# Modulation pieces taken four together, one in each 32-column group of TensorE

### Which function is being tuned?

```python
silu_c = jax.nn.silu(c)                 # one row of 1024
silu_cc = jax.nn.silu(c_ctx)            # the row for the context tokens
for i in range(DEPTH):                  # DEPTH = 2
    mod = (silu_c @ ada_w[i] + ada_b[i])[:, None, :]    # ada_w[i]: 1024 x 6144
    mod_c = silu_cc @ ada_w[i] + ada_b[i]
    sh1, sc1, g1, sh2, sc2, g2 = jnp.split(mod, 6, axis=-1)
    ...
# layer 0, the stage that shares its time with them:
z = short_conv3(u @ in_w + in_b, conv_w, conv_b)        # in_w: 1024 x 3072
x0, x1, v = jnp.split(z, 3, axis=-1)
vg = (v * x1).astype(F32)
y = jnp.fft.irfft(jnp.fft.rfft(vg, n=n, axis=1) * jnp.fft.rfft(k, n=n, axis=0)[None], n=n, axis=1)[:, :L]
```

### Which lines change?

Pieces go through TensorE in fours: piece k of a four writes to partitions 32k and 32k+1 of one PSUM bank, so each has its own group of 32 columns of the array. Each iteration of the loop has one four (two pieces of layer 0 and two of layer 1), in its first channel step; VectorE no longer computes pieces. The last four pieces are one four as well, after the third round of the convolution. Bias loads, bias adds and stores go in fours.

```diff
-        mod_piece = [mod_t[64 * b:64 * b + 2, :] for b in range(2)]
+        mod_piece = [mod_t[32 * k:32 * k + 2, :] for k in range(4)]
+        mod_four = [psum[32 * k:32 * k + 2, 6, :] for k in range(4)]
+        FOUR = [f"ada{l}_{u}" for l in range(2) for u in range(2)]
...
-                    load(f"ada0_{u}", 4096, ada(0, 4 + 2 * i + u), i, k8, (S["ad_done"], 4 * i + 2 * u + 1))
-                    load(f"ada1_{u}", 4096, ada(1, 1 + 2 * i + u), i, k8)
+                    load(f"ada0_{u}", 4096, ada(0, 4 + 2 * i + u), i, k8, (S["ad_done"], 4 * i + u + 1))
+                    load(f"ada1_{u}", 4096, ada(1, 1 + 2 * i + u), i, k8, (S["ad_done"], 4 * i + u + 3))
             for k in range(4):
-                if k >= 2:
-
-                    sp.wait_ge(S["ad_done"], 19 + k)
                 load(f"ada_last{k}", 4096, ada(1, (0, 9, 10, 11)[k]), 0, k8)
-            sp.wait_ge(S["ad_done"], 23)
+            sp.wait_ge(S["ad_done"], 24)
...
+            def ada_four(names, i=0):
+
+                for name in names:
+                    wait_piece(pe, name, i)
+                w = [piece(name).rearrange("p (c n) -> p c n", c=DC) for name in names]
+                for c in range(DC):
+                    for k in range(4):
+                        m = mm(mod_four[k], scT[:, c, :], w[k][:, c, :], start=(c == 0), stop=(c == DC - 1))
+                m.then_inc(S["ad_done"], 4)
...
-                    ada_piece(f"ada0_{u}", 4 * i + 2 * u + 4, 0, i, False)
+                    if u == 0:
+                        pe.wait_ge(S["ad_ready"], 4 * i + 4)
+                        ada_four(FOUR, i)
...
-                    pe.wait_ge(S["ad_ready"], 4 * i + 2 * u + 4)
-                    pe.wait_ge(S["ip_pm"], 2 * m_ + 2)
-                    for s in range(2):
-                        m = mm(mod_psum[1][0], C(C_PICK + 2 * s, 2), ada_sums[u][:, s, :], start=(s == 0), stop=(s == 1))
-                    m.then_inc(S["ad_done"], 1)
...
                     conv_back(k - 1, (0, 1))
-                ada_piece(f"ada_last{k}", 20 + k, k % 2)
                 if k >= 1:
                     conv_back(k - 1, (2, 3))
+                if k == 2:
+                    pe.wait_ge(S["ad_ready"], 20)
+                    ada_four([f"ada_last{n}" for n in range(4)])
+                    pe.drain()
+                    for n in range(4):
+                        pe.sem_inc(w_used[W[f"ada_last{n}"][0]], 1)
...
+            def four_bias(i):
+
+                dve.wait_ge(S["ad_ldq"], 64 * i + 64)
+                dve.wait_ge(S["ad_done"], 4 * i + 8)
+                for k in range(4):
+                    m = tt(mod_piece[k], mod_four[k], mod_piece[k], ALU.add)
+                m.then_inc(S["ad_ready"], 4)
...
-                    dve.wait_ge(w_loaded[W[f"ada1_{u}"][0]], 16 * (LANDED[f"ada1_{u}"] + 1) + 16 * i)
-                    w = piece(f"ada1_{u}").rearrange("p (c n) -> p c n", c=DC)
-                    for c in range(DC):
-                        for s in range(2):
-                            acc = ada_sums[u][:, s, :]
-                            m = ts(acc, w[:, c, :], scT[:, c, s:s + 1], None, ALU.mult) if c == 0 else \
-                                stt(acc, w[:, c, :], scT[:, c, s:s + 1], acc, ALU.mult, ALU.add)
...
-                    ada_bias(4 * i + 2 * u + 4, 0, 32 * i + 16 * u + 32)
-
+                    if u == 0:
+                        four_bias(i)
                     dve.wait_ge(S["ip_vt"], m_ + 1)
...
-                    ada_bias(4 * i + 2 * u + 5, 1, 32 * i + 16 * u + 32, 1)
...
-                ada_bias(20 + k, k % 2, 16 * (10 + k // 2))
                 if k >= 1:
                     back(k - 1, (2, 3))
+                if k == 2:
+                    four_bias(4)
```

More of the change, by code:

```diff
@@ L81 @@
 C_ROPE = C_TOK + TILES
-C_PICK = C_ROPE + LAT_TILES * 64
-C_END = C_PICK + 4
+C_END = C_ROPE + LAT_TILES * 64
 def shape_constants():
@@ L106, in shape_constants @@
         small[:, C_ROPE + 64 * t + 32:C_ROPE + 64 * t + 64] = np.sin(a)
-    small[:, [C_PICK, C_PICK + 3]] = 1
     w = np.pi * np.outer(np.arange(SEQ), 2 * np.arange(SEQ) + 1) / (2.0 * SEQ)
@@ L231, in build @@
             silu_c f_pre f_arg f_sin f_w3 f_h f_k f_kdone
-            ad_done ad_ready ad_ld0 ad_ld1 ad_st0 ad_st1
+            ad_done ad_ready ad_ld0 ad_ld1 ad_st0 ad_st1 ad_ldq ad_stq
             n_ssq n_var n_std n_h n_T n_hT n_st0 n_st1
@@ L312, in build @@
         mod_first = [slot(4)[64 * (n % 2):64 * (n % 2) + 2, 3072 + 512 * (n // 2):3584 + 512 * (n // 2)] for n in range(4)]
-        mod_piece = [mod_t[64 * b:64 * b + 2, :] for b in range(2)]
+        mod_piece = [mod_t[32 * k:32 * k + 2, :] for k in range(4)]
+        mod_four = [psum[32 * k:32 * k + 2, 6, :] for k in range(4)]
+        FOUR = [f"ada{l}_{u}" for l in range(2) for u in range(2)]
         mod_psum = [[psum[64 * b + 32 * k:64 * b + 32 * k + 2, 6, :] for k in range(2)] for b in range(2)]
-        ada_sums = [slot(4 + u)[:, 3072:4096].rearrange("p (s n) -> p s n", s=2) for u in range(2)]
         hy_rows = hy_rows_t[:, :]
@@ L400, in end_phase, with mod_stored @@
             eng.wait_ge(S["phase"], 3 * ended[name])
-        def mod_stored(eng, pieces):
+        def mod_stored(eng, fours):
             for b in range(2):
-                eng.wait_ge(S[f"ad_st{b}"], 8 * pieces)
+                eng.wait_ge(S[f"ad_st{b}"], 32)
+            if fours > 1:
+                eng.wait_ge(S["ad_stq"], 64 * (fours - 1))
         def load_cols(eng, l):
@@ L457, in _ @@
             dma(f_bias, row(a["hy_f_bias"][0])).then_inc(S["ld_dft"], 16)
-            mod_stored(sp, 4)
+            mod_stored(sp, 1)
             load_cols(sp, 0)
@@ L643, in _ @@
                     m.then_inc(S["ip_vt"], 1)
-                    pe.wait_ge(S["ad_ready"], 4 * i + 2 * u + 4)
-                    pe.wait_ge(S["ip_pm"], 2 * m_ + 2)
-                    for s in range(2):
-                        m = mm(mod_psum[1][0], C(C_PICK + 2 * s, 2), ada_sums[u][:, s, :], start=(s == 0), stop=(s == 1))
-                    m.then_inc(S["ad_done"], 1)
             pe.drain()
             for u in range(2):
-                pe.sem_inc(w_used[W[f"ada0_{u}"][0]], 4)
+                for l in range(2):
+                    pe.sem_inc(w_used[W[f"ada{l}_{u}"][0]], 4)
                 pe.sem_inc(w_used[W[f"hy_in_{u}"][0]], 4)
@@ L1054, in _ @@
                     m_ = 2 * i + u
-                    act.wait_ge(S["ip_pm"], 2 * m_ + 1)
+                    act.wait_ge(S["ip_pm"], m_ + 1)
                     for o, part in enumerate((1, 2, 0)):
@@ L1061, in _ @@
             end_phase(act, 3)
-            mod_stored(act, 20)
+            mod_stored(act, 5)
             dma(op_rows[:, 0, :], row(a["hy_out_b"][0])).then_inc(S["ld_rows2"], 16)
@@ L1080, in _ @@
             moe_loads(0)
-            mod_stored(act, 24)
+            mod_stored(act, 6)
             load_cols(act, 1)
@@ L1287, in transform, with ada_bias @@
                         link(tt(f_K[:, ft, cols], f_K[:, ft, cols], f_bias[:, cols], ALU.add))
-            def ada_bias(n, b, count, halves=2):
+            def ada_bias(n, b, count):
                 dve.wait_ge(S[f"ad_ld{b}"], count)
                 dve.wait_ge(S["ad_done"], n + 1)
-                dst = mod_first[n] if isinstance(n, int) and n < 4 else mod_piece[b]
-                if halves == 2:
-                    link(tt(dst, mod_psum[b][1], dst, ALU.add))
+                dst = mod_first[n]
+                link(tt(dst, mod_psum[b][1], dst, ALU.add))
                 tt(dst, mod_psum[b][0], dst, ALU.add).then_inc(S["ad_ready"], 1)
+            def four_bias(i):
[4 more added lines that the diff above has]
+                m.then_inc(S["ad_ready"], 4)
             def norm_cols(k):
@@ L1368, in _ @@
             with dve.Fori(0, 4) as i:
-                link.enter(i, 2 * (6 + DC - 1 + 1))
+                link.enter(i, 2 * 6)
                 for u in range(2):
@@ L1825, in _, with four_biases, four_stores, pieces_of @@
             flat_bias = a["ada_b"].rearrange("l n -> (l n)")
[L1827 to L1835, removed]
-                pool.sem_inc(S["ordered"], 1)
[L1837 to L1841, removed]
+            def four_biases(qs):
+                for k in range(4):
+                    pool.dma_start(mod_piece[k], flat_bias[bass.ds(qs[k] * 512, 512)].rearrange("(o n) -> o n", o=1)
+                                   .partition_broadcast(2)).then_inc(S["ad_ldq"], 16)
+            def four_stores(i, qs):
+                pool.wait_ge(S["ad_ready"], 4 * i + 8)
+                pool.sem_inc(S["ordered"], 1)
+                for k in range(4):
+                    l, q = qs[k]
+                    pool.dma_start(mod_d[l, :, bass.ds(q * 512, 512)], mod_piece[k]).then_inc(S["ad_stq"], 16)
+            def pieces_of(i):
+                return [4 + 2 * i, 5 + 2 * i, 13 + 2 * i, 14 + 2 * i]
+            def places_of(i):
+                return [(0, 4 + 2 * i), (0, 5 + 2 * i), (1, 1 + 2 * i), (1, 2 + 2 * i)]
```

(10 more changed lines are left out.)

### Where does the old version spend its time?

How to read it: one execution, slowest core, us unless ns; L and a number is a source line. 1 busy time by engine, 2 the same in 40 slices (tenths; PEclk the granted TensorE clock), 3 DMA queues, 4 the chain that set the end, 5 groups by cost and what they waited for, 6 DMA issues and landing times.

```text
span 1519.4 us, 11985 instructions
## 1 busy us (share of the span) xinstructions
PE 1327.0 (87%) x4163; PEld 617.2 (41%) x4163; DVE 524.7 (35%) x959; ACT 181.7 (12%) x370; POOL 76.4 (5%) x132
## 2 busy tenths in 40 slices
PE   4789999999989999899999637866989999999990
PEld 0333333435547444344444224432545444444440
DVE  2486877855442303010001064444434020011002
ACT  0300000000011010000000042112311010000010
POOL 0000000000000000000000100000000100000001
PEclk9889999999996999999999869876998999999996
DMA  8745757156851535899999480004032799999972
GB/s 274 253 150 179 261 171 241 64 208 243 331 204 48 187 124 224 341 393 406 403 412 397 151 319 0 1 1 179 1 100 76 283 392 370 410 398 397 409 282 104
DMA packets 93699, 356.46 MB, mean 235 GB/s; under 512 B 9135, under 2 KB 34376, under 8 KB 79908
## 3 DMA queue, kind: packets, MB, share of 16 engines
q1 hardware_dynamic: 73188, 298.34, 50.9%
q0 software_dynamic: 10432, 33.76, 6.1%
q10 hardware_dynamic: 10048, 23.96, 4.3%
HBM read 326.57 MB, written 29.46 MB: 234 GB/s over the span
## 4 chain that ended last, share of the span: by engine, by line
PE 71%; DMA 13%; DVE 8%; ACT 3%; SPq 2%; issue 2%; DVEq 1%; POOL 0%; ACTq 0%; POOLq 0%
PE psum L740 13%; PE psum L636 11%; DMA weight_ring<-in_exp_w 10%; PE psum L757 10%; PE psum L769 7%; PE psum L699 5%; PE psum L902 4%; PE psum L590 2%; PE psum L782 2%; PE psum L675 2%; PE psum L799 2%; PE psum L720 1%; PE psum L941 1%; ACT blocks L1195 1%; DMA weight_ring<-in_ada_w 1%
## 5 line engine op out<-in xcount | busy, mean ns | idle before, releaser
L740 PE MATMUL psum<-weight_ring,blocks 128*128 128x512 f32 x704 | 314.4, 606 | 2.6 <-DVE blocks L1523 2.6
L740 PEld LDWEIGHTS psum<-weight_ring,blocks 128*128 128x128 f32 x704 | 135.5, 195 | 166.1 <-issue 163.1
L636 PE MATMUL psum<-blocks,weight_ring 128*128 128x512 f32 x384 | 170.0, 603 | 6.8 <-ACTq L1051 6.8
L757 PE MATMUL psum<-weight_ring,blocks 128*128 128x512 f32 x352 | 155.1, 593 | 0.3 <-issue 0.3
L769 PE MATMUL psum<-weight_ring,blocks 128*64 128x512 f32 x256 | 117.3, 613 | 14.8 <-DMA weight_ring<-in_exp_w 14.7
L770 PE MATMUL psum<-weight_ring,blocks 128*64 128x512 f32 x256 | 117.6, 614 | 0.0
L636 PEld LDWEIGHTS psum<-blocks,weight_ring 128*128 128x128 f32 x384 | 73.4, 193 | 103.6 <-issue 96.0
L1516 DVE TENSOR_TENSOR blocks<-blocks,psum 128x512 f32<-128x512 f32 x22 | 15.1, 687 | 264.3 <-ACT blocks L1095 264.3
L757 PEld LDWEIGHTS psum<-weight_ring,blocks 128*128 128x128 f32 x352 | 65.2, 190 | 75.3 <-issue 75.2
L590 PE MATMUL psum<-weight_ring,small_values 128*2 128x512 f32 x256 | 64.1, 647 | 18.2 <-DMA weight_ring<-in_ada_w 18.2
L1380 DVE SCALAR_TENSOR_TENSOR weight_ring<-weight_ring,small_values 128x512 f32<-128x512 f32 x112 | 79.2, 749 | 2.0
(11 more groups left out here) (246 smaller groups left out, 1306.2 us busy)
## 6 DMA issues: line engine op xcount, KB each, us to landing
weight_ring<-in_exp_w SPq DMA_DIRECT2D x96, 2048.0 KB, 12.2
weight_ring<-in_ada_w SPq DMA_DIRECT2D x24, 2048.0 KB, 12.9
weight_ring<-in_hy_in_w SPq DMA_DIRECT2D x24, 512.0 KB, 5.4
weight_ring<-in_sh_w SPq DMA_DIRECT2D x6, 2048.0 KB, 15.5
expert_out<-dft POOLq DMA_DIRECT2D x1, 12288.0 KB, 35.3
expert_out<-blocks ACTq DMA_DIRECT2D x16, 512.0 KB, 10.9
blocks<-mod_rows ACTq DMA_DIRECT2D x11, 512.0 KB, 5.1
weight_ring<-in_hy_out_w SPq DMA_DIRECT2D x2, 2048.0 KB, 10.2
```

Of the source, the lines that this page charges most:

```text
L636: m = mm(bank(3 * u + o), w[:, part, c, :], hT[:, c, :], start=(c == 0), stop=(c == DC - 1))
L740: m = mm(bank(k), lhs(c), w[:, c, :], start=(c == 0), stop=(c == DC - 1))
L757: m = mm(bank(5 + n), moe_hidT[b][:, c, :], w[:, c, n * 512:(n + 1) * 512], start=(c == 0), stop=(c == FC - 1))
```

### How long did it take before?

| | before |
|---|---|
| median of three runs | 1511.09 us (1508.09 to 1513.28) |
| profiled execution, its own time | 1521.04 us |
| its span | 1519.4 us |
| TensorE busy | 1327.0 us (87%) |
| VectorE busy | 524.7 us (35%) |
| TensorE, VectorE busy from 96.4 to 313.4 us (the loop) | 216.91 us, 163.27 us; granted clock 0.99, DMA 187 GB/s |
| TensorE, VectorE busy from 313.4 to 391.7 us (the convolution) | 70.54 us, 42.22 us; granted clock 1.00, DMA 262 GB/s |

### What did the forecast say?

The prediction took TensorE to bound the loop of eight channel steps. The loop's -11 us and the convolution's +7.1 us were to net -4 to -5 us, giving 1506.5 us, range 1499 to 1520 us.

### What happened to the run time?

The edit hardly moved the run time (+0.41%).

The changed kernel takes 1517.03 us (median of 20 runs, 1511.01 to 1524.41) where the kernel before takes 1509.89 us (1505.16 to 1517.42): ratio 1.0041, 95% interval 1.0025 to 1.0057. By the ratio it is slower by about 6 us, between 4 and 9.

What follows compares the result with a forecast made beforehand.

Steps and rivals of the forecast that it cites:

- The forecast's own terms, -11 and +7.1: Whole kernel: the loop of channel steps gives -11 us, the convolution's last four pieces +7.1 us; net -4 to -5 us.
- How long four pieces take: TensorE: 64 matmuls on four column groups run in 16 slots of 0.43 us, about 7.1 us.
- The strongest way to the other side: Four groups run only two at a time, passes queuing in order: four pieces take 14.1 us, kernel about 1540 us; no own chance.
- The reason given: TensorE column groups: two matmuls start together despite the first's second pass between them, so none need wait behind another group's pass.
- That VectorE's work on the pieces was off the path: Loop of eight channel steps: removing VectorE's share gains only the 1.81 us per step that TensorE spends summing it.
- The loop: Eight channel steps: four iterations give -14.3 us; with less gained at the loop's end, -11 us in all.
- the 4.6 assumed: Loop's end, last projection to convolution: about 4.6 of 6.75 us remain, VectorE's last filter and copy being uncovered; 2.1 us gained.
- The four pieces laid open in the convolution: Convolution: the last four pieces, formerly hidden under VectorE, stand between the inverse and fourth forward transforms, +7.1 us.
- The step that failed: Convolution: its whole loss was taken as the +7.1 us of the four last pieces, no longer hidden under VectorE.

### Why was the prediction wrong: the moved pieces had kept TensorE's clock up?

The forecast was 1506.5 us with a range of 1499 to 1520 us, most likely faster by a little. The time of 1517 us lies in the range, but the sign is wrong: 0.41% slower (0.25 to 0.57%). A chance of 0.23 had been left for slower. That the time lies in the range is luck: the loop gained 4.0 us more than forecast and the convolution lost 11.6 us more, and part of the second was made up by the first. The forecast's own terms, -11 and +7.1, come to -3.9 us, which from the 1511.1 us of the kernel before is 1507.2 us; the 1506.5 us is 0.7 us below its sum.

**The main cause.** The last four modulation pieces, one in each round of the convolution, had cost nothing, since they ran while VectorE multiplied, and they kept TensorE busy there. Taken together after the third round they leave it idle for 6.55 us before the second forward transform and for 4.85 us in the middle of each inverse transform they had stood in, where it had been idle for 1.50 and 1.31 us. The granted clock falls from 1.00 (2.4 GHz) to 0.50 (1.2 GHz), and the transforms behind the gaps run partly at half speed. Filling these gaps of the changed kernel with matmuls whose result nothing reads brought the clock back to 1.00 behind the first transform and the ratio from 1.0041 to 0.9979; from loop start to output projection it took 290.2 us where the changed kernel takes 299.5 us. With only the last four moved and the old loop, the kernel was 15 us slower (1.0097); with only the loop changed and the last four pieces left one in each round, 15 us faster (0.9902). The Trainium skill, page "TensorE: Matmul & The Clock Gate", section "Why this matters for your kernels", advises to leave no long idle gaps between bursts of matmuls, as the clock else goes back to half. The traces agree: 1.00 in the rounds with a piece (kernel before) or a filler, 0.50 in or behind the gaps of the changed kernel, and a half inverse transform of 3.69 us with a piece or filler ahead of it, 5.4 to 6.1 us without.

**How long four pieces take: right.** They were to run four at a time and take 7.1 us; they take 6.98 us, against 2 x 3.53 for two pieces in the old way. That is 1.75 us for a piece, half of 3.53. The strongest way to the other side, two groups at a time and 14.1 us, didn't come about. The Trainium skill, same page, section "Measured speedup vs the span model", has a measured speedup of 2.38 for three column groups of 32; no run here has three, and this case shows four groups at twice the rate of two, in float32. The reason given, that a matmul need not wait behind another group's second pass, isn't shown: the trace doesn't tell in which order the passes stand in the queue.

**That VectorE's work on the pieces was off the path: right.** VectorE's busy time in the loop fell from 163 to 70 us, and TensorE stayed busy without a break.

**The loop: right way, size too small.** Forecast -11 us, measured -15.0 us (217.74 to 202.74). The 4.0 us more: the projections are a little shorter, 20.60 in place of 20.80 us and 23.17 in place of 23.91 us in the first step, 2.1 us over the eight steps; between the last projection and the convolution 3.8 us were left in place of the 4.6 assumed, 0.8 us; the four pieces were 0.1 us shorter, 0.5 us in four iterations; three groups of transposes took 0.44 in place of 0.59 us, 0.45 us.

**The four pieces laid open in the convolution: right.** Forecast +7.1 us; they take 6.98 us with 0.6 us of idle time behind them, where the kernel has a drain, and the transform behind takes 7.12 in place of 6.88 us. The kernel with the gaps filled took 290.2 us to the output projection, and the kernel with the loop's fours alone 282.4 us: 7.8 us.

**The step that failed** is the one that took the 7.1 us of the four pieces for all that the convolution loses. It went by what the pieces cost and not by what their absence does to the instructions around them; that they ran under VectorE was seen, that TensorE would then be idle there was not priced. The convolution lost 18.7 us: 7.8 us laid open, 9.3 us at the lower clock in the rounds (299.5 - 290.2; 2.5 us in the second forward transform, 2.1, 1.7 and 3.0 us in the parts of the inverse transform behind the three gaps of 4.85 us), and 1.6 us in the first transform (8.78 in place of 7.15 us), which follows a gap of 3.35 us at the loop's end that the loop's last two pieces had covered. The forecast had this gap, as the 4.6 us left at the loop's end, but put no clock on it. With the loop's -15.0 that makes +3.7 us.

**What stays open.** The timed difference is 4 to 9 us, and the traces up to the output projection account for 3.7, just below it. For the three kernels of the experiments (only the loop changed, only the last four moved, the gaps filled) the traces up to there give -13.3, +17.6 and -5.6 us against the kernel before, within what was timed (-19 to -10, +10 to +19, -6 to -0.5). From the output projection to the first expert matmul both traces take 80.6 us, the attention layer takes 230.1 us before and 230.2 us after, and the expert stages differ from one execution to the next by more than the rest. Whether 2 or 3 us more are lost there, or the clock in the rounds is lower in other executions than in the profiled one, isn't shown. Why gaps of about the same length cost differently (4.85 us of idle time cost 2.1, 1.7 and 3.0 us) is open too.

### What carries over to other kernels?

Work that hides in another engine's time can still be worth its place, because it keeps TensorE's clock up: before moving small matmuls out of a stage bound by VectorE, look how long TensorE will be idle there, and price the matmuls behind each gap, in part, at half the clock; here a gap of 3.3 to 6.6 us cost 1.6 to 3.1 us. Where such work is batched, batch it in a stage that TensorE bounds and leave it spread where it fills gaps; here the loop's fours alone gave 1%, and taking the last four together gave all of it back. If the granted clock of a stage falls after a change, matmuls that nothing reads, put into the gaps, can tell whether the idle time was the reason, as they did here.

### What did the runs show that was not expected?

- With 64 more matmuls in the trace the changed kernel became faster, its ratio to the kernel before 0.9979 in place of 1.0041; they are worth 9.3 us in the convolution.
- Behind a gap of 3.35 us at the loop's end the first transform began at a granted clock of 0.50 and took 8.78 us, after 199 us in which TensorE had been busy all the time. At the same place the kernel before had 0.83 us of idle time and 7.15 us.
- Gaps of about the same length did not cost the same: behind 4.85 us of idle time one half of the inverse transform took 5.76 us and the next 5.38 us, where full speed is 3.69 us, and behind the 3.02 us that the fillers left before the second forward transform it took its full-speed 7.13 us.
